# Row statistic of x from token rows, unscaled copies of the first keys, and values ahead of q, in a hybrid decoder layer

**Profile.** One profiled execution on the slowest core, in us unless ns is written; L12 is line 12 of the kernel. 1 busy time (PEld: TensorE's weight loads), 2 busy tenths in 40 slices (PEclk: granted clock), 3 DMA queues, 4 the chain that ended last, 5 costly groups with the idle time before them and its releaser, 6 DMA issues.

```text
span 357.5 us, 4605 instructions; the slowest of 8 cores (350.8 to 357.5 us)
## 1 busy us (share of the span) xinstructions
PE 332.0 (93%) x1778; PEld 282.9 (79%) x1778; DVE 273.0 (76%) x292; ACT 233.9 (65%) x321; POOL 55.0 (15%) x55
## 2 busy tenths in 40 slices
PE   4899679999989999997999899999998999999992
PEld 3688368888868889997999697998776888888882
DVE  0789978993384698879884788868858977978763
ACT  3868604563665777576652687968679977787642
POOL 2458520000000073242501010000040000000001
PEclk9999999999999999999999999999998999999999
DMA  6998300724627331078109969939999999999901
GB/s 106 244 226 239 130 0 3 235 73 160 237 99 253 119 124 54 1 237 250 47 14 304 293 226 293 375 142 325 270 339 342 348 346 342 347 351 333 363 1 59
DMA packets 19558, 73.72 MB, mean 206 GB/s; under 512 B 1616, under 2 KB 9808, under 8 KB 11600
## 3 DMA queue, kind: packets, MB, share of 16 engines
q1 hardware_dynamic: 19392, 73.41, 62.6%
q10 hardware_dynamic: 144, 0.02, 0.1%
HBM read 72.90 MB, written 0.52 MB: 205 GB/s over the span
## 4 chain that ended last, share of the span: by engine, by line
PE 67%; DVE 13%; DMA 8%; ACT 5%; SPq 3%; issue 2%; POOL 1%; POOLq 0%; ACTq 0%; DVEq 0%
PE ps L1136 20%; PE ps L1138 20%; PE ps L1137 20%; DMA w_raw<-weights 8%; DVE w_lo L342 6%; PE ps L1142 4%; PE ps L1283 3%; SPq L399 2%; DVE xT_lo L320 2%; ACT w_hi L314 1%; SPq L395 1%; ACT xT_hi L315 1%; ACT x_squares L524 1%; PE ps L1225 1%; PE ps L1226 1%
## 5 line engine op out<-in xcount | busy, mean ns | idle before, releaser
L342 DVE TENSOR_TENSOR w_lo<-w_raw,w_hi 128x1024 fp32r<-128x1024 f32 (+2 forms) x96 | 146.3, 1556 | 27.7 <-ACT w_hi L314 27.7
L314 ACT ACTIVATE w_hi<-w_raw 128x1024 fp32r<-128x1024 f32 (+2 forms) x96 | 118.0, 1272 | 21.2 <-DMA w_raw<-weights 21.0
L1136 PE MATMUL ps<-w_hi,h_T 128*128 128x512 f32 x80 | 32.9, 412 | 2.6 <-DVE w_lo L342 2.2
L1136 PE MATMUL ps<-w_hi,xT_hi 128*128 128x512 f32 x80 | 31.4, 393 | 1.2 <-DVE w_lo L342 1.2
L1138 PE MATMUL ps<-w_hi,h_T 128*128 128x512 f32 x80 | 31.9, 398 | 0.0
L1137 PE MATMUL ps<-w_lo,h_T 128*128 128x512 f32 x80 | 31.8, 397 | 0.0
L1138 PE MATMUL ps<-w_hi,xT_lo 128*128 128x512 f32 x80 | 31.2, 390 | 0.0
L1137 PE MATMUL ps<-w_lo,xT_hi 128*128 128x512 f32 x80 | 31.2, 390 | 0.0
L320 DVE SCALAR_TENSOR_TENSOR xT_lo<-xT,gains_and_bias,xT_hi 128x512 fp32r<-128x512 f32 x16 | 20.7, 1328 | 9.9 <-POOL x_square_sums L443 6.7
L1136 PE MATMUL ps<-xT_hi,w_hi 128*128 128x512 f32 x60 | 24.0, 400 | 3.1 <-DVE xT_lo L320 2.3
L1136 PE MATMUL ps<-w_hi,ff_hidden_T 128*128 128x512 f32 x64 | 25.0, 390 | 0.0
(11 more groups left out here) (217 smaller groups left out, 760.3 us busy)
## 6 DMA issues: line engine op xcount, KB each, us to landing
w_raw<-weights SPq DMA_DIRECT2D x58, 1024.0 KB, 10.7
xT<-xt SPq DMA_DIRECT2D x16, 256.0 KB, 8.0
w_raw<-weights SPq DMA_DIRECT2D x8, 256.0 KB, 8.6
w_raw_A<-weights SPq DMA_DIRECT2D x1, 1024.0 KB, 5.8
w_raw_B<-weights SPq DMA_DIRECT2D x1, 1024.0 KB, 5.7
memT<-mem_t SPq DMA_DIRECT2D x1, 1024.0 KB, 5.6
mem_rows<-mem_rows SPq DMA_DIRECT2D x1, 1024.0 KB, 5.4
h<-x_own SPq DMA_DIRECT2D x1, 512.0 KB, 10.4
```

The source lines that it names most:

```text
L314: return nc.scalar.activation(out, src, ACT.Copy)
L342: dve.tensor_tensor(piece(W_LO, u, j), piece(W_RAW, u, j), f32(piece(W_HI, u, j)), ALU.subtract).then_inc(w_lo, 1)
L1136: mm(out, s_hi, m_hi, start=first, stop=False)
```

**Timings so far.**

| | us |
|---|---|
| median of 3 runs | 358.6 (357.95 to 358.74) |
| the profiled execution | 359.2 |
| span of its slowest core, core 2 | 357.5 |
| spans of the other cores | 350.8 to 356.4 |

**Computes.**

```python
def rms_norm(x, g):
    xf = x.astype(jnp.float32)
    y = xf * lax.rsqrt(jnp.mean(xf * xf, axis=-1, keepdims=True) + EPS)
    return (y * g.astype(jnp.float32)).astype(x.dtype)

def mixer(xn, w_in, ...):
    proj = xn @ w_in
    u = jax.nn.gelu(proj[..., :GM_WIDTH])
    gv = jax.nn.gelu(proj[..., GM_WIDTH:2 * GM_WIDTH])
    qkv = proj[..., 2 * GM_WIDTH:].reshape(b, s, 3, SB_HEADS, SB_HEAD_DIM)
    ...                      # spatial gating of u, gv; stick-breaking attention of q, k, v
    return merged @ w_out

    xn = rms_norm(h, norm_mix_g[l])
    h = h + mixer(xn, w_in[l], ...)
    h = h + cross_attention(rms_norm(h, norm_cross_g[l]), mem_n, ...)
    h = h + sq_relu_mlp(rms_norm(h, norm_ffn_g[l]), w_ff1[l], w_ff2[l])
    return rms_norm(h, norm_final_g)
```

**Change tried.** A second copy of x comes in as token rows (`x_rows`, 4 MB a core, in four transfers of 1 MB, issued by SP behind the value weights and ahead of `U_Q`), into the space where the keys' splits are written later. ScalarE squares each of its 8 blocks of 128 tokens with an accumulated sum (`x_squares`), which is the statistic's sum directly. Gone are the squares of the transposed x, GpSimd's 15 sums, the ones matrix, the splits of the sum, the product with ones, the diagonals. ScalarE copies the four half-0 blocks of keys from PSUM unscaled (`K_RAW`), and `keys_scale` reads these; the keys of half 1 are still read from PSUM. On TensorE all keys run through without the statistic; the two turns now stand in front of V0 and V1 and use bank 3, so the first waits for `k_raw` at 4 and `wide_made`. The order becomes V0, V1, V2, V3, Q, V4. On ScalarE and VectorE the values of blocks 0 and 1 and the weights of Q are split among the keys instead of behind them, and `values_hi(3)` stands ahead of the gate unit's split and of `q_scaled`.

```diff
-TOKEN_GROUPS = ("V0", "V1", "V2", "Q", "V3", "V4", "U", "V5", "GV", "V6", "V7")
-TOKEN_BANK = {"V0": 0, "V1": 1, "V2": 2, "Q": 3, "V3": 0, "V4": 2, "U": 3, "V5": 0, "V6": 1, "GV": 2, "V7": 0}
+TOKEN_GROUPS = ("V0", "V1", "V2", "V3", "Q", "V4", "U", "V5", "GV", "V6", "V7")
+TOKEN_BANK = {"V0": 0, "V1": 1, "V2": 2, "V3": 3, "Q": 0, "V4": 2, "U": 3, "V5": 0, "V6": 1, "GV": 2, "V7": 0}
...
-    SQ = at("x_squares", [P, 4, HALF], F32, 180)
-    ACC = at("x_square_sums", [P, SEQ], F32, 188)
+    K_RAW = at("keys_raw", [P, 4, HALF], F32, 180)
+    X_ROWS = at("x_rows", [P, TB, D], F32, 128)
...
             for u in (U_V, U_V + 1):
                 load_unit(u)
+            for i in range(TB // 2):
+                sp.dma_start(X_ROWS[:, 2 * i:2 * i + 2, :], x_rows[:, 2 * i:2 * i + 2, :]).then_inc(x_rows_in[i], 16)
...
-            pool.wait_ge(x_in[0], 16)
-            pool.tensor_tensor(blocks(ACC[:, halves[0]]), X_RAW[:, 0:4, 0, :], X_RAW[:, 0:4, 0, :], ALU.mult).then_inc(acc_added, 1)
-            added = 1
-            for i in range(1, 2 * KC):
-                half, k = divmod(i, KC)
-                if k:
-                    pool.wait_ge(x_sq, i)
-                    pool.wait_ge(acc_added, added)
-                    pool.tensor_tensor(ACC[:, halves[half]], ACC[:, halves[half]], SQ[:, i % 4, :], ALU.add).then_inc(acc_added, 1)
-                    added += 1
...
-            rstd(RS, SS, D, diag, 2)
+            rstd(RS, SS, D, x_summed, TB)
...
+            def x_squares(b):
+                act.wait_ge(x_rows_in[b // 2], 16)
+                nc.scalar.activation(X_ROWS[:, b, :], X_ROWS[:, b, :], ACT.Square, accum_out=SS[:, b:b + 1]).then_inc(x_summed, 1)
...
-                if k:
-                    x_square(k, 0)
             for k in range(KC):
                 x_split_hi(k, 1)
-                x_square(k, 1)
-            weights_hi(act, U_V)
-            act.wait_ge(acc_added, 2 * KC - 1)
-            split_hi(SUM_HI[:, :], ACC[:, :]).then_inc(sum_hi, 1)
-            weights_hi(act, U_V + 1)
+            for f in range(4):
+                act.wait_ge(k_done, f + 1)
+                nc.scalar.activation(K_RAW[:, f, :], PS[:, f, :], ACT.Copy).then_inc(k_raw, 1)
+            weights_hi(act, U_V, U_V + 1)
+            for b in range(TB):
+                x_squares(b)
...
-            for i in range(2 * HEADS // 2):
-                keys_hi(i)
...
-            values_hi(0)
-            weights_hi(act, U_Q, U_Q + 1)
-            values_hi(1)
+            for i in range(HEADS):
+                keys_hi(i)
+                if i == 3:
+                    values_hi(0)
+                if i == 4:
+                    weights_hi(act, U_Q)
+                if i == 5:
+                    weights_hi(act, U_Q + 1)
+                if i == 6:
+                    values_hi(1)
             values_hi(2)
+            values_hi(3)
             weights_hi(act, U_GVA)
             act.wait_ge(group_done, group_count("Q"))
             nc.scalar.activation(Q[:, :], PS[:, TOKEN_BANK["Q"], :], ACT.Copy, scale=R_OWN).then_inc(q_scaled, 1)
-            values_hi(3)
...
-                dve.wait_ge(*((x_sq, i) if i else (acc_added, 1)))
                 split_lo(X_LO[:, b, k, :], X_RAW[:, b, k, :], X_HI[:, b, k, :], gain(G_MIX, k)).then_inc(x_lo, 1)
...
-            weights_lo(dve, U_V)
-            dve.wait_ge(sum_hi, 1)
-            split_lo(SUM_LO[:, :], ACC[:, :], SUM_HI[:, :]).then_inc(sum_lo, 1)
-            weights_lo(dve, U_V + 1)
...
-            diagonals(DG[:, :, :], blocks(PS[:, 6:8, :].rearrange("p b n -> p (b n)")), TB, 0, SS)
+            weights_lo(dve, U_V, U_V + 1)
...
-                dve.wait_ge(k_done, i + 1)
+                dve.wait_ge(*((k_done, i + 1) if half else (k_raw, i + 1)))
                 dve.wait_ge(rows_copied, half + 1)
                 if i >= 2:
                     dve.wait_ge(k_lo, i - 1)
-                nc.vector.tensor_tensor(KS[:, i % 2, :], PS[:, i, :], R[:, halves[half]], ALU.mult).then_inc(k_scaled, 1)
+                nc.vector.tensor_tensor(KS[:, i % 2, :], PS[:, i, :] if half else K_RAW[:, i, :], R[:, halves[half]], ALU.mult).then_inc(k_scaled, 1)
...
             copy_r(0)
             keys_scale(0)
             for i in range(HEADS):
-                if i == 1:
+                if i == 3:
                     copy_r(1)
                 if i + 1 < HEADS:
                     keys_scale(i + 1)
                 keys_lo(i)
-            values_lo(0)
-            weights_lo(dve, U_Q, U_Q + 1)
-            values_lo(1)
+                if i == 3:
+                    values_lo(0)
+                if i == 4:
+                    weights_lo(dve, U_Q)
+                if i == 5:
+                    weights_lo(dve, U_Q + 1)
+                if i == 6:
+                    values_lo(1)
             values_lo(2)
+            values_lo(3)
             weights_lo(dve, U_GVA)
-            values_lo(3)
...
-            pe.wait_ge(sum_lo, 1)
-            for half in range(2):
-                mm(PS[:, 6 + half, :], ONES[:, :], SUM_HI[:, halves[half]], start=True, stop=False)
-                last = mm(PS[:, 6 + half, :], ONES[:, :], SUM_LO[:, halves[half]], start=False, stop=True)
-            last.then_inc(sums_done, 1)
             keys(1, 1, range(KC))
 
-            pe.wait_ge(wide_made, 1)
-            turn(lambda b: DG[:, b, :], 7, range(4), range(4)).then_inc(wide_turned, 1)
-            keys(1, 2, range(4))
-            pe.wait_ge(rows_copied, 1)
-            turn(lambda b: DG[:, b, :], 7, range(4), range(4, TB)).then_inc(wide_turned, 1)
-            keys(1, 2, range(4, KC))
-            pe.wait_ge(rows_copied, 2)
+            keys(1, 2, range(KC))
             keys(1, 3, range(KC))
...
-            pe.wait_ge(k_scaled, 1)
+            pe.wait_ge(k_raw, 4)
+            pe.wait_ge(wide_made, 1)
+            turn(lambda b: DG[:, b, :], 3, range(4), range(4)).then_inc(wide_turned, 1)
             token_group("V0", 0, U_V, U_V + 1, False)
-            pe.wait_ge(k_scaled, 2)
+            pe.wait_ge(rows_copied, 1)
+            turn(lambda b: DG[:, b, :], 3, range(4), range(4, TB)).then_inc(wide_turned, 1)
             token_group("V1", 1, U_V, U_V + 1, False)
-            pe.wait_ge(k_scaled, 3)
             token_group("V2", 2, U_V, U_V + 1, False)
-            pe.wait_ge(k_scaled, 4)
+            pe.wait_ge(rows_copied, 2)
+            token_group("V3", 3, U_V, U_V + 1, False)
+            pe.wait_ge(v_lo, 1)
             token_group("Q", OWN, U_Q, U_Q + 1)
-            pe.wait_ge(v_lo, 1)
-            token_group("V3", 3, U_V, U_V + 1, False)
             pe.wait_ge(v_lo, 2)
             pe.wait_ge(q_scaled, 1)
             turn(lambda f: Q[:, tok(f)], 1, range(4), range(4)).then_inc(q_turned, 1)
             pe.wait_ge(v_lo, 3)
             token_group("V4", 4, U_V, U_V + 1, False)
+            pe.wait_ge(v_lo, 4)
             token_group("U", OWN, U_U, U_U + 1)
-            pe.wait_ge(v_lo, 4)
```

More of the change, by code:

```diff
@@ L122, in group_count, with build @@
     return TOKEN_GROUPS.index(name) + 1
-def build(nc, xt, x_own, mem_t, mem_rows, weights, small, w_spatial, v_gain, final_gain, y):
+def build(nc, xt, x_rows, x_own, mem_t, mem_rows, weights, small, w_spatial, v_gain, final_gain, y):
     base = (nc.sbuf_base + 31) // 32 * 32
@@ L203, in build @@
     ident_r = misc("identity_r", [P, P], F32R)
-    ONES = misc("ones", [P, P], F32R)
     h_at = misc_at[0]
@@ L255, in build @@
     made, masks_made = sem("made"), sem("masks_made")
-    x_hi, x_sq, x_lo, acc_added = (sem(n) for n in ("x_hi", "x_sq", "x_lo", "acc_added"))
-    sum_hi, sum_lo, sums_done, diag, wide_made, wide_turned, rows_copied = (
-        sem(n) for n in ("sum_hi", "sum_lo", "sums_done", "diag", "wide_made", "wide_turned", "rows_copied"))
+    x_hi, x_lo, x_summed = (sem(n) for n in ("x_hi", "x_lo", "x_summed"))
+    x_rows_in = [sem(f"x_rows_in{i}") for i in range(TB // 2)]
+    wide_made, wide_turned, rows_copied = (sem(n) for n in ("wide_made", "wide_turned", "rows_copied"))
     mean, rstd_made = sem("mean"), sem("rstd_made")
     RSTD_X, RSTD_MEM, RSTD_GV, RSTD_O0, RSTD_A, RSTD_O1, RSTD_H1, RSTD_H2, RSTD_H3 = range(1, 10)
-    k_done, k_scaled, k_hi, k_lo = (sem("k_" + n) for n in ("done", "scaled", "hi", "lo"))
+    k_done, k_raw, k_scaled, k_hi, k_lo = (sem("k_" + n) for n in ("done", "raw", "scaled", "hi", "lo"))
     group_done, v_hi, v_lo = sem("group_done"), sem("v_hi"), sem("v_lo")
@@ L515, in x_split_hi @@
                 split_hi(X_HI[:, b, k, :], X_RAW[:, b, k, :], gain(G_MIX, k)).then_inc(x_hi, 1)
-            def x_square(k, half):
-                i = KC * half + k
-                b = slice(4 * half, 4 * half + 4)
-                before = i - 4
-                if before > 0:
-                    act.wait_ge(acc_added, before + (before < KC))
-                out = SQ[:, i % 4, :] if k else ACC[:, halves[half]]
-                nc.scalar.activation(blocks(out), X_RAW[:, b, k, :], ACT.Square).then_inc(x_sq, 1)
```

(28 more changed lines are left out.)

8 lines of the change are left out of this document (removed).

**After the run.** Run time went down by 1.5%.

The changed kernel takes 353.8 us (median of 5 runs, 352.5 the lowest), where the kernel before took 358.4 beside it. The ratio is 0.985, with a 95% interval from 0.982 to 0.988; measured a second time, it was 0.987 (0.983 to 0.991). So it is faster by 1.3 to 1.5%, 4.6 to 5.4 us, where 6.5 had been forecast; 353.8 lies in the range, 1.7 above the forecast.

A forecast was written before the change was run, and what follows sets the result against it. It took x's statistic chain, then TensorE's matmuls, as the bound. First turn at 56.5 plus 36.9 put U at 93.4 instead of 99.87, 6.5 us earlier: 358.6 becomes 352.1 us, range 350.2 to 355.8.

The forecast's parts named there:

- What bounds the kernel, and VectorE under GpSimd: Front: x's statistic chain holds TensorE; beside GpSimd's sums VectorE's lo parts of x take 1.45 us, not 0.74.
- E: Time when all keys are done on TensorE: 56.4 us, 180 matmuls at 0.2267 us from 15.61; possibly 55.6.
- T: Time when the spread statistic (`wide_made`) is there: 56.3 us, paced by token-row transfers at 349 GB/s.
- P: First turn in front of V0, at the later of E and T: 56.5 us.
- Behind P, and q: First turn to U: 36.9 us, with a new 1.9 us TensorE wait at q's turn for q's scaling.
- Reading the keys from SBUF instead of PSUM: VectorE's keys scaling: reading `K_RAW` is worth 0.01 us each by rows; the skill's page would give 0.26 us in all.
- From U on, everything moves by the same: From U to the end, instructions, loads and waits stay the same, so all of it moves 6.5 us earlier.
- the forecast's own case: Whole kernel: 352.1 us, with 350.9 to 353.6 about it; chance 0.58.
- A: Rival at the first turn: statistic late by some us through slower token-row transfers; 353.6 to 358 us; chance 0.20.
- B: Rival at the first turn: token rows become the last thing, kernel slower than before, 359.3 or 361.1 us; chance 0.04.
- C: Rival with more gain: E 0.8 us earlier, faster stream, 1 us wait at q; 349.5 to 350.9 us; chance 0.15.
- D: Rival at 262 to 296 us: gain lost later to busy DMA engines, end stays at 358.6; chance 0.03.

The follow-up runs named there:

- the 48 turns: Changed kernel with 1.5 MB more transferred ahead of the token rows, plus 48 identity turns on TensorE before the spread-statistic wait: 360.4 us, ratio 1.003.
- 1.5 MB more: Changed kernel with 1.5 MB of unread transfers added ahead of the token rows: 361.3 us, ratio 1.006.

**Why the prediction came out as it did.**

*What bounds the kernel, and VectorE under GpSimd*: right, and the larger part of the gain at U. The kernel before without the additions reaches U 5.0 us earlier, of 6.2 for the whole change.

*E, the end of the keys, 56.4*: this step failed. It was 51.7 to 56.3 on the eight cores, 54.6 in the middle. I had put the return of the idle time at the front, 0.8 us, at nothing "because T covers it"; and I had taken core 2's start of the kernel before for all. The first matmul of x comes at 6.3 to 11.0 us on the eight cores, and from it to E it is 45.1 to 46.5 us, where the forecast has 56.4 - 9.5 = 46.9. On core 3, the slowest, the early start is 3.2 of the 4.7 us that it was off. T covered all this, but as a wait of TensorE: 0.9 to 3.8 us on five cores.

*T, 56.3, and P, 56.5*: right. The first turn was at 54.1 to 57.3, on the five cores that waited for it at 55.3 to 57.3. The token rows came at the pace of the row that I took, 340 against 349 GB/s. The Trainium skill's 358 for each of two streaming cores (HBM Reference, section Specifications) lies 5% above that.

*The price of waiting at P*: missed. I let a wait cost itself. On cores 3 and 6 it also took the clock to 1.2 GHz, and the way from the first turn to q's turn grew from 29.4 to 30.8 us on core 3. That core 3 reached U at 93.6, where 93.4 was forecast, is in part luck: its first turn came 1.0 us earlier than forecast, and the clock took 1.4 back. So 1.4 us of gain were lost there that the sum did not know of.

*Behind P, and q*: the sum was right, 36.7 against 36.9, on the cores whose clock stayed. In it, q's turn came 0.4 us earlier than I had it (P + 29.4, not 29.8), and the way from there to U took 0.2 more (7.3, not 7.1). Q ended at P + 28.3, not 27.9, so the new wait of TensorE was 1.0 to 1.1 us, not 1.9. The prediction names no gain from the order, and the old order measured 0.3 us better at U.

*Reading the keys from SBUF instead of PSUM*: VectorE's timeline on core 3 of the changed kernel has both.

```profile
62.72 0.69 DVE L834 TENSOR_TENSOR keys_scaled<-keys_raw,x_rstd_rows 128x512 f32<-128x512 f32 x1
...
65.52 0.69 DVE L834 TENSOR_TENSOR keys_scaled<-ps,x_rstd_rows 128x512 f32<-128x512 f32 x1
```

The scaling takes 0.69 us from either, so the row decides and not the 0.065 us between them that the Trainium skill's page (VectorE: DVE Perf Modes, the TRN2 errata) gives.

*From U on, everything moves by the same*: right by the trace. The rest takes 252.2 to 257.6 us in both kernels. At U, 99.9 of the slowest core before became 93.6 (6.3 us, against 6.5), and the spans 357.5 and 351.2.

*The time*: 4.6 to 5.4 us instead of 6.5. Of the profiled execution's 6.3 us by the span, 0.8 are lost between the span and the time: 2.5 us lie between the two, where it was 1.7. That belongs to the change. It is 1.7 to 1.8 in all 40 runs of the kernel before beside the experiments, and 2.4 to 2.5 in all nine of the changed one; 2.1 with the additions back, 2.1 to 2.3 in the kernel before without them, and up to 3.3 in that with the 48 turns. The prediction took this term as unchanged; what makes it longer is open. By its own bands, 353.8 lies 0.2 us outside the forecast's own case (350.9 to 353.6), in A's.

*The rivals*: A's number came without A's cause. Its sign was there, a first turn that waits more than 2 us for the spread column (cores 3 and 6), but the statistic was at most 0.8 us late (57.3 against 56.5, on core 7); it was the keys that were early. B didn't occur, but its mechanism was shown with 1.5 MB more. C's idea that E can come early was right, but its gain can't be had while T stands where it does: with the rows first 2.2 us more were had, 352.3. D, the gain lost later, is out by the rest's equal length.

**What to carry to other kernels.**

When a chain of small steps leaves the critical path, ask what runs beside it: here the larger part of the gain was that GpSimd's additions no longer doubled VectorE's instructions. A statistic that comes by a longer transfer is only worth it if its first reader can be put behind other work, and its place in the order of transfers and in each engine's queue must be moved together. Two events that are forecast to meet should be priced on both sides: whichever comes first waits, and a wait of TensorE can cost more than its length. And a sum that starts from one core's first matmul carries that core's start with it: here the cores start up to 4.7 us apart.
